# Expert loop: stacked bias parts, silu read from the accumulation banks, selecting row on ScalarE

### Which function is being tuned?

```python
def expert_block(args):
    xb, e = args
    hid = xb @ w_mlp1[e] + b_mlp1[e]
    glu = jnp.minimum(hid[..., ::2], SWIGLU_LIMIT)
    lin = jnp.clip(hid[..., 1::2], -SWIGLU_LIMIT, SWIGLU_LIMIT)
    act = glu * jax.nn.sigmoid(SWIGLU_ALPHA * glu) * (lin + 1.0)
    return act @ w_mlp2[e] + b_mlp2[e]
```

### What was edited?

The high and low parts of the biases now lie under each other on 64 partitions (two such groups, one for each half of the 2048 columns), and the selecting row picks both at once: four bias products with 64 rows instead of eight with 32. The 1 of (lin + 1) goes into the biases ahead of the loop. ScalarE takes silu(1.702 glu) straight from the banks in place of the sigmoid of the clipped gate; the clip is made on the result, in the one product that is left on VectorE, and the factor 1.702 is divided out where the turned activation is copied. ScalarE takes over the selecting row, and the index of a gather is made earlier in the loop.

```diff
+GLU_SCALE = 1.702
+GLU_MOST = float(7.0 / (1.0 + np.exp(-GLU_SCALE * 7.0)))
 
...
-        b1 = [sb(n, [E, 2 * F], F32R) for n in ("b1_high", "b1_low")]
-        hid, sg, act_sb, y = sb("hidden", [P, 2, F]), sb("sigmoid", [P, F]), sb("act", [P, F]), sb("y", [P, D])
-        idx, chosen = [sb(f"index_now{q}", [P, 1], I32) for q in range(2)], sb("expert_row", [E, P], F32R)
-        glu, lin = hid[:, 0, :], hid[:, 1, :]
-        b1_raw = hid[0:E].rearrange("e two n -> e (two n)")
+        b1 = sb("b1_parts", [P, 2, BANK], F32R)
+        four = sb("ident_four", [P, E])
+        lin, sg, act_sb, y = sb("lin", [P, F]), sb("sigmoid", [P, F]), sb("act", [P, F]), sb("y", [P, D])
+        idx, chosen = [sb(f"index_now{q}", [P, 1], I32) for q in range(2)], sb("expert_row", [P, P], F32R)
+        b1_raw = sb("b1_raw", [P, 2, BANK])
...
-                sp.dma_start(b1_raw, W["b_mlp1"][0]).then_inc(b1_full.sem, 16)
+                for g in range(4):
+                    rows = slice(g * E, (g + 1) * E)
+                    sp.dma_start(b1_raw[rows], W["b_mlp1"][0].rearrange("e (i two n) -> e i two n", two=2, n=BANK)[:, :, g // 2, :]).then_inc(b1_full.sem, 16)
+                    sp.dma_start(four[rows], W["ident"][0:E, 0:E]).then_inc(b1_full.sem, 16)
...
-                        pe.wait_ge(*hidden_taken(e))
+                        pe.wait_ge(*glu_taken(e))
+                        pe.wait_ge(*lin_taken(e))
                     for n in range(4):
-                        cols = slice(n * BANK, (n + 1) * BANK)
-                        nc.tensor.matmul(banks[:, n, :], chosen[:], b1[0][:, cols], start=True, stop=False)
-                        nc.tensor.matmul(banks[:, n, :], chosen[:], b1[1][:, cols], start=False, stop=False)
+                        rows = slice(n % 2 * 2 * E, (n % 2 + 1) * 2 * E)
+                        nc.tensor.matmul(banks[:, n, :], chosen[rows], b1[rows, n // 2, :], start=True, stop=False)
...
-                def copy_x(e, hidden_done):
+                def choose(e):
+                    nc.scalar.activation(chosen[:], four[:, bass.ds(e, 1)].broadcast_to([P, P]), ACT.Copy).then_inc(expert_chosen.sem, 1)
+
+                def copy_x(e):
                     act.wait_ge(*x_turned(e + 1))
-                    if hidden_done is not None:
-                        act.wait_ge(*moe.used(hidden_done))
                     nc.scalar.activation(xT[0][:], turned_banks, ACT.Copy).then_inc(xT_high.sem, 1)
 
...
                     hidden_done = moe.through(moe.first_piece(e, last_first))
+                    act.wait_ge(*moe.used(hidden_done))
+                    if output:
+                        act.wait_ge(*act_ready(e))
+                    nc.scalar.activation(sg[:], pair[:, 0, :], ACT.Silu, scale=GLU_SCALE).then_inc(glu_taken.sem, 1)
                     if not last:
-                        copy_x(e + 1, hidden_done)
-                    act.wait_ge(*glu_ready(e + 1))
-                    nc.scalar.activation(sg[:], glu, ACT.Sigmoid, scale=1.702).then_inc(sigmoid_ready.sem, 1)
+                        copy_x(e + 1)
+                        choose(e + 1)
                     for k in range(E_PARTS):
                         moe.split_high(act, (e + 1, k - W2_PIECES))
                     act.wait_ge(*act_turned(e + 1))
                     if output:
                         act.wait_ge(*moe.used(moe.through(moe.second_piece(e - 1, last_second))))
-                    nc.scalar.activation(actT[0][:], turned_banks, ACT.Copy).then_inc(actT_high.sem, 1)
+                    nc.scalar.activation(actT[0][:], turned_banks, ACT.Copy, scale=1.0 / GLU_SCALE).then_inc(actT_high.sem, 1)
                     if output:
                         copy_y(e - 1, reused)
 
-                act.wait_ge(*b1_full(16))
-                nc.scalar.activation(b1[0][:], b1_raw, ACT.Copy).then_inc(b1_high.sem, 1)
-                copy_x(0, None)
+                act.wait_ge(*b1_open(1))
+                nc.scalar.activation(b1[:], b1_raw[:], ACT.Copy).then_inc(b1_high.sem, 1)
+                choose(0)
+                copy_x(0)
...
-                def index(e, q, h, reused):
-                    if reused:
+                def index(e, q, h=None):
+                    if h is not None:
                         dve.wait_ge(*gathered[q](16 * h))
                     nc.vector.tensor_scalar(idx[q][:], moe.index[:, bass.ds(e * BLOCKS, 1)], 0, None, ALU.add).then_inc(index_ready.sem, 1)
-
-                def choose(e):
-                    nc.vector.tensor_scalar(chosen[:], core.ident[0:E, bass.ds(e, 1)].broadcast_to([E, P]), 0.0, None, ALU.add).then_inc(expert_chosen.sem, 1)
 
                 def low_x(e):
                     dve.wait_ge(*xT_high(e + 1))
                     nc.vector.tensor_tensor(xT[1][:], turned_banks, xT[0][:], ALU.subtract).then_inc(xT_low.sem, 1)
 
-                def body(e, q, h, last=False, output=True):
-                    if not last and output:
-                        index(e + 1, 1 - q, h + (1 if q else 0), True)
+                def body(e, q, h, last=False, output=True, ahead=True):
                     for k in range(W1_PIECES - E_PARTS, W1_PIECES):
                         moe.split_low(dve, moe.first_piece(e, k))
                     for k in range(W2_PIECES if output else 0):
                         moe.split_low(dve, moe.second_piece(e - 1, k))
-                    dve.wait_ge(*moe.used(moe.through(moe.first_piece(e, last_first))))
-                    nc.vector.tensor_scalar(glu, pair[:, 0, :], 7.0, None, ALU.min).then_inc(glu_ready.sem, 1)
-                    nc.vector.tensor_scalar(lin, pair[:, 1, :], 7.0, -7.0, ALU.min, ALU.max).then_inc(hidden_taken.sem, 1)
+                    moe.split_low(dve, (e + 1, -W2_PIECES))
+                    dve.wait_ge(*glu_taken(e + 1))
+                    if output:
+                        dve.wait_ge(*act_ready(e))
+                    nc.vector.tensor_scalar(lin[:], pair[:, 1, :], 8.0, -6.0, ALU.min, ALU.max).then_inc(lin_taken.sem, 1)
                     if not last:
                         low_x(e + 1)
-                        choose(e + 1)
-                    for k in range(2):
-                        moe.split_low(dve, (e + 1, k - W2_PIECES))
-                    dve.wait_ge(*hidden_taken(e + 1))
-                    dve.wait_ge(*glu_ready(e + 1))
+                    if ahead:
+                        index(e + 2, q, h + 1)
+                    moe.split_low(dve, (e + 1, 1 - W2_PIECES))
+                    dve.wait_ge(*lin_taken(e + 1))
                     if output:
                         dve.wait_ge(*act_turned(e))
-                    nc.vector.scalar_tensor_tensor(out=act_sb[:], in0=lin, scalar=1.0, in1=glu, op0=ALU.add, op1=ALU.mult).then_inc(pre_act.sem, 1)
-                    moe.split_low(dve, (e + 1, 2 - W2_PIECES))
-                    dve.wait_ge(*pre_act(e + 1))
-                    dve.wait_ge(*sigmoid_ready(e + 1))
-                    nc.vector.tensor_tensor(act_sb[:], act_sb[:], sg[:], ALU.mult).then_inc(act_ready.sem, 1)
-                    for k in range(3, E_PARTS):
+                    nc.vector.scalar_tensor_tensor(out=act_sb[:], in0=sg[:], scalar=GLU_SCALE * GLU_MOST, in1=lin[:], op0=ALU.min, op1=ALU.mult).then_inc(act_ready.sem, 1)
+                    for k in range(2, E_PARTS):
                         moe.split_low(dve, (e + 1, k - W2_PIECES))
                     dve.wait_ge(*actT_high(e + 1))
-                    nc.vector.tensor_tensor(actT[1][:], turned_banks, actT[0][:], ALU.subtract).then_inc(actT_low.sem, 1)
-
-                index(0, 0, 0, False)
-                index(1, 1, 0, False)
-                choose(0)
+                    nc.vector.scalar_tensor_tensor(out=actT[1][:], in0=turned_banks, scalar=1.0 / GLU_SCALE, in1=actT[0][:], op0=ALU.mult, op1=ALU.subtract).then_inc(actT_low.sem, 1)
+
+                index(0, 0)
+                index(1, 1)
+                odd = b1_raw[:].rearrange("p i (n two) -> p i two n", two=2)[:, :, 1, :]
+                dve.wait_ge(*b1_full(16 * 8))
+                nc.vector.tensor_scalar(odd, odd, 1.0, None, ALU.add).then_inc(b1_open.sem, 1)
                 dve.wait_ge(*b1_high(1))
-                nc.vector.tensor_tensor(b1[1][:], b1_raw, b1[0][:], ALU.subtract).then_inc(b1_low.sem, 1)
+                for g in (1, 3):
+                    rows = slice(g * E, (g + 1) * E)
+                    last = nc.vector.tensor_tensor(b1[rows], b1_raw[rows], b1[rows], ALU.subtract)
+                last.then_inc(b1_low.sem, 1)
```

More of the change, by code:

```diff
@@ L1311, in experts_stage @@
     nc = core.nc
-    names = ("index_ready", "x_turned", "xT_high", "xT_low", "hidden_taken", "glu_ready", "sigmoid_ready", "pre_act", "act_ready",
+    names = ("index_ready", "x_turned", "xT_high", "xT_low", "lin_taken", "glu_taken", "act_ready",
              "act_turned", "actT_high", "actT_low", "y_taken", "expert_chosen", "y_stored")
```

(14 more changed lines are left out.)

### What does the profiler show before the change?

One profiled execution on the slowest core, in us unless ns is written; L12 is line 12 of the kernel. 1 busy time (PEld: TensorE's weight loads), 2 busy tenths in 40 slices (PEclk: granted clock), 3 DMA queues, 4 the chain that ended last, 5 costly groups with the idle time before them and its releaser, 6 DMA issues. The chain is left out here.

```text
span 3381.2 us, 41649 instructions
## 1 busy us (share of the span) xinstructions
PE 2986.6 (88%) x13705; PEld 2358.4 (70%) x13705; DVE 2264.6 (67%) x3153; ACT 1614.3 (48%) x2067; POOL 171.0 (5%) x98
## 2 busy tenths in 40 slices
PE   7767796389999999999999359889999998899998
PEld 5544565378888888888888247557888775578887
DVE  6546744389999999999999446455444555654444
ACT  5322332167777777777777132433222324432332
POOL 0000000201001000100100200000000000000000
PEclk9876658589999999999999669899999999999999
DMA  9300000379999999999999332113333321132332
GB/s 356 116 18 0 4 1 3 119 279 376 373 372 360 375 373 356 376 376 367 363 375 341 117 116 69 32 44 118 94 99 95 105 75 51 51 100 81 100 100 87
DMA packets 263300, 610.07 MB, mean 180 GB/s; under 512 B 21116, under 2 KB 113036, under 8 KB 263144
## 3 DMA queue, kind: packets, MB, share of 16 engines
q1 hardware_dynamic: 245712, 549.31, 44.9%
q0 software_dynamic: 10816, 37.11, 3.0%
q10 hardware_dynamic: 6648, 22.00, 1.6%
HBM read 583.10 MB, written 25.24 MB: 180 GB/s over the span
## 5 line engine op out<-in xcount | busy, mean ns | idle before, releaser
L1179 DVE TENSOR_TENSOR weights_low<-pieces,weights_high 128x1024 fp32r<-128x1024 f32 x768 | 914.7, 1216 | 56.0 <-ACT weights_high L1172 17.1
L1172 ACT ACTIVATE weights_high<-pieces 128x1024 fp32r<-128x1024 f32 x768 | 796.1, 1058 | 206.1 <-PE banks L373 203.6
L371 PE MATMUL banks<-weights_high,xT_high 128*128 128x512 f32 x1024 | 403.9, 394 | 0.0
L373 PE MATMUL banks<-weights_high,xT_low 128*128 128x512 f32 x1024 | 400.3, 391 | 0.0
L372 PE MATMUL banks<-weights_low,xT_high 128*128 128x512 f32 x1024 | 400.2, 391 | 0.0
L1875 ACT ACTIVATE weights_high<-pieces 128x1024 fp32r<-128x1024 f32 x192 | 201.0, 1054 | 358.9 <-DMA pieces<-in_w_up 257.9
L1879 DVE TENSOR_TENSOR weights_low<-pieces,weights_high 128x1024 fp32r<-128x1024 f32 x192 | 233.8, 1223 | 128.9 <-ACT weights_high L1875 127.5
L371 PE MATMUL banks<-hT_high,weights_high 128*128 128x512 f32 x704 | 282.9, 402 | 2.8 <-DVE hT_low L2808 2.8
L372 PE MATMUL banks<-hT_low,weights_high 128*128 128x512 f32 x704 | 275.3, 391 | 0.0
L373 PE MATMUL banks<-hT_high,weights_low 128*128 128x512 f32 x704 | 275.0, 391 | 0.0
L371 PEld LDWEIGHTS banks<-weights_high,xT_high 128*128 128x128 f32 x1024 | 193.2, 189 | 51.5 <-issue 12.2
(11 more groups left out here) (410 smaller groups left out, 4964.8 us busy)
## 6 DMA issues: line engine op xcount, KB each, us to landing
pieces<-in_w_mlp SPq DMA_DIRECT2D x768, 512.0 KB, 7.7
pieces<-in_w_up SPq DMA_DIRECT2D x64, 512.0 KB, 4.1
pieces<-in_w_down SPq DMA_DIRECT2D x64, 512.0 KB, 3.5
pieces<-in_w_in SPq DMA_DIRECT2D x56, 512.0 KB, 5.0
pieces<-in_w_ada SPq DMA_DIRECT2D x48, 512.0 KB, 8.8
expert_out<-y ACTq DMA_DIRECT2D x32, 512.0 KB, 7.2
pieces<-in_w_out SPq DMA_DIRECT2D x16, 512.0 KB, 4.4
pieces<-in_w_o SPq DMA_DIRECT2D x8, 512.0 KB, 5.2
```

The costliest lines, as they stand in the source:

```text
L371: nc.tensor.matmul(out, a[0], b[0], start=start, stop=False)
L373: return nc.tensor.matmul(out, a[1], b[0], start=False, stop=stop)
L1172: self.core.nc.scalar.activation(self.hi[:, c % E_PARTS, :], self.raw[:, c % E_RAW, :], ACT.Copy).then_inc(self.high.sem, 1)
L1179: self.core.nc.vector.tensor_tensor(self.lo[:, c % E_PARTS, :], self.raw[:, c % E_RAW, :], self.hi[:, c % E_PARTS, :], ALU.subtract).then_ ...
```

### How fast was the old version?

| | |
|---|---|
| median of 3 runs | 3383.8 us (3382.62 to 3386.22) |
| profiled execution | 3383.07 us |
| its span in the profile | 3381.2 us |
| mean granted TensorE clock | 0.911 |
| busy share PE, DVE, ACT, POOL | 88%, 67%, 48%, 5% |
| chain that ended last, largest | PE 36%, DVE 4% |
| DMA for one expert | 24 weight pieces, one gather of rows, one store of rows, 512 KB each |

### Faster or slower?

The kernel now needs 1.5% less time.

The changed kernel took 3336.6 us (median, 3331.97 to 3339.61) against 3385.01 us before: a ratio of 0.9854, 95% interval 0.9837 to 0.9871, about 48 us faster. It is more than forecast, and outside the range.

A forecast was written before the change was run, and what follows sets the result against it. TensorE was taken to set the pace of the expert loop, with DMA the near limit. Four fewer bias products, 0.93 us an expert or 30 us over 32 experts, took 3385.01 us to a forecast 3355 us, range 3345 to 3372.

The forecast's parts named there:

- the four products that are left at 0.23 us each: TensorE's bias products: four of eight removed at about 0.23 us each, worth 0.93 us an expert, 30 us over 32.
- should not change its time: TensorE's bias products: going from 32 to 64 rows leaves the time of a product, about 0.23 us, as it was.
- relieving VectorE is no gain by itself: VectorE in the expert loop: loses about 2.5 us of work an expert, no gain since it is not the pacer.
- about a microsecond: Activation chain: its one product ends about 1012 us, TensorE came for it at 1013.24, so about a microsecond is left.
- a loop that stays at 375 GB/s: DMA in the expert loop: if only 375 GB/s hold, an expert takes 36.3 us and a gain of 19 us remains.
- The rival that would have made the kernel slower: ScalarE: silu and copy each reload the table at 1.28 us, TensorE waits 1.4 us an expert, about 3399 us; slower 0.05.

### Why was the prediction wrong?

**The main cause: the bias products run in pairs.** On TensorE the bias part of an expert went from 2.05 to 0.66 us. That is 1.39 us for each of 32 experts, some 44 us of the 48 that the kernel gained. The prediction had 0.93 us an expert, 30 us: it took the four products that are left at 0.23 us each, one after the other. This is the step that failed. In the trace they start two at a time, at 1002.8 and at 1003.2 us, so four products take two turns, a turn being the time of one product, 0.23 us and some more at the ends of the stretch. With all four put on partitions 0 to 63 they start one by one, the stretch was 1.14 us, which the prediction had counted, and the expert 35.80 us instead of 35.33. So products over partitions 0 to 63 run beside those over 64 to 127, and this pairing is worth 0.47 us, 15 us over 32 experts; the other 0.91 us are the four products fewer, as predicted. The Trainium skill, "TensorEngine Tiling (Array Packing)", section "Key Properties", says that tiles of the array, here two of 64 rows, can load weights and multiply in parallel; the trace agrees (two starts at once, 0.66 against 1.14 us). That 64 rows in place of 32 "should not change its time" was right for a product taken alone: on one half four of them follow at 0.23 us, as the eight did before.

**The activation was on the path, by 0.2 us.** The prediction said that relieving VectorE is no gain by itself, since TensorE never waits. The kernel before did wait: the activation was ready 0.13 us before TensorE turned (transposed) it, and that turning started 0.39 us behind the product ahead of it where 0.23 is the step. The profile puts this gap down to "issue", and the prediction took it for slack. With all of the change but the biases the expert fell from 36.90 to 36.69 us, 0.2 us or some 6 us in all, the first two experts took 3 us less beyond that, and the kernel took 3376.43 us, 10 to 14 us less than before. In the changed kernel the activation is ready 1.64 us ahead, where the prediction had "about a microsecond".

**Without that rework the kernel would have gained 18 us.** With the biases alone changed it took 3368.77 us. TensorE's round was then 35.5 us wherever nothing held it, but about every second round it lost some 1.7 us waiting for the gathered rows of the next expert, and the mean of 29 rounds was 36.45 us, 0.9 us or 27 us in all above that: GpSimd's instruction for the gather took up to 11.4 us beside VectorE's run of low parts, and in the rounds with the wait the rows came up to 18.5 us after their issue; before it was 10 to 12 us in every round. The prediction had no term for the gather at all. Moving the index of the gather earlier, on top of the biases, removed the wait: 3344.02 us. Leaving the index late, but with the rest of the change, removed it too: 3332.11 us, with half a microsecond to spare. So two things in the change each prevent the wait, and it takes one of them. Between the biases with an early index and the whole change (ratios to before of 0.9881 and 0.9854) lie some 9 us, the activation's 0.27 us an expert: with the early index its turning starts 0.46 us behind the product before it, with the whole change 0.23 us. The intervals of the two ratios overlap, so this is read from the rounds, 35.60 and 35.33 us.

**DMA did not limit.** The prediction allowed for a loop that stays at 375 GB/s, with 383 at a share of 1. The changed kernel moves 384 to 389 GB/s at a share of 1.00 between 900 and 1700 us, and TensorE has no gap there. An extrapolated share is a rough ceiling.

**No table is reloaded.** The rival that would have made the kernel slower, ScalarE loading its table anew for silu and for the copies at 1.28 us each, did not come: the loop has one load. The Trainium skill, "ScalarE: Activation LUTs", section "Table sets: the hidden batching unit", says that cheap functions such as copy are in every set; the trace agrees.

**Around the loop it evens out.** The biases now come in eight small loads and the first bias product starts 7.2 us later; 1.0 us of it came before the loop. The first two experts give back 4.6 us beyond their share of the shorter round, and the end of the loop another 3.9 us with its last round.

### What carries over to other kernels?

When few rows are contracted, count turns and not products: two products on different halves of the partitions cost one turn, so high and low parts stacked on 64 partitions and spread over both halves fell from eight turns to two. When the pacing engine gets faster, look at every transfer that must land within its round, with the time from issue to landing beside the time that is left, also where no wait shows yet. And a gap labelled "issue" right behind an input that has just become ready may be a wait for that input: here it went, 0.2 us an expert, when the input came earlier.

### What did the runs show of the hardware that was not expected?

- The pairs do not need neighbours in the queue on different halves: written in the order half 0, half 0, half 1, half 1, the four products still start two at a time (stretch 0.67 us). By the starts of the weight loads (0.007 us apart, against 0.108 us with all four on one half) the product written third started ahead of the one written second; the trace does not name the halves, so this is inferred.
- GpSimd's issue of the same gather took 1.1 us where its index was made right behind the low part of the turned rows, 9.0 us where a run of 16 low parts followed in the lighter round, and with the biases alone up to 11.4 us, next to rounds of mostly 1.3 to 1.8 us just behind one in which TensorE had waited. The Trainium skill, "SBUF — State Buffer", section "SBUF: two separate sides", says that a VectorE operation with two SBUF inputs and a GpSimd operation that reads SBUF shut each other out. The long times fit that; but low parts with two such inputs also run beside the 1.1 us ones, and no run here tells what decides.
- With stacked biases and an early index VectorE had only 4.6 of 200 us free (1200 to 1400 us), and TensorE still kept 35.60 us.
